# Fetching paged key and value caches by row gathers instead of one DMA for each page

**Profile.** One profiled execution on the slowest core, in us unless ns is written; L12 is line 12 of the kernel. 1 busy time (PEld: TensorE's weight loads), 2 busy tenths in 40 slices (PEclk: granted clock), 3 DMA queues, 4 the chain that ended last, 5 costly groups with the idle time before them and its releaser, 6 DMA issues.

```text
span 2095.3 us, 26096 instructions
## 1 busy us (share of the span) xinstructions
PE 1872.0 (89%) x9628; PEld 1571.3 (75%) x9628; DVE 1149.1 (55%) x1375; ACT 870.6 (42%) x987; POOL 190.7 (9%) x235
## 2 busy tenths in 40 slices
PE   6998669757998887899999989999999999997898
PEld 3998548645886666799799768867876886885798
DVE  4875335897851111122344337873885885885532
ACT  3332235445432222232132326753773773774432
POOL 1110112332321211100000000000000000000000
PEclk9999879878999887799999859997999999999999
DMA  7554213322445234347365517984995995996440
GB/s 209 133 137 115 71 51 94 88 62 79 131 142 138 89 103 132 94 127 258 123 179 144 153 41 274 366 285 145 367 366 162 364 371 188 333 366 204 141 126 26
DMA packets 389873, 365.41 MB, mean 174 GB/s; under 512 B 20804, under 2 KB 363892, under 8 KB 388664
## 3 DMA queue, kind: packets, MB, share of 16 engines
q1 hardware_dynamic: 381560, 345.03, 52.8%
q0 software_dynamic: 8192, 18.89, 3.0%
HBM read 353.15 MB, written 10.72 MB: 174 GB/s over the span
## 4 chain that ended last, share of the span: by engine, by line
PE 69%; DVE 10%; issue 9%; POOLq 9%; ACT 2%; DMA 1%; DVEq 0%; POOL 0%; SPq 0%; ACTq 0%
PE psum L1335 19%; PE psum L626 17%; POOLq L1183 8%; PE psum L643 8%; PE psum L699 5%; PE psum L1322 5%; PE psum L609 4%; PE psum L661 2%; PE psum L1263 2%; PE psum L575 1%; PE psum L692 1%; DVE arena L1980 1%; DVE arena L1978 1%; PE psum L1307 1%; ACT weights_high L1581 1%
## 5 line engine op out<-in xcount | busy, mean ns | idle before, releaser
L830 DVE TENSOR_TENSOR weights_low<-arena,weights_high 128x2048 fp32r<-128x2048 f32 x192 | 439.5, 2292 | 81.0 <-ACT weights_high L725 81.0
L1335 PE MATMUL psum<-input_high,weights_high 128*128 128x320 f32 x1264 | 414.9, 328 | 43.0 <-ACT arena L1644 23.8
L725 ACT ACTIVATE weights_high<-arena 128x2048 fp32r<-128x2048 f32 x192 | 367.3, 1916 | 90.6 <-PE psum L626 56.1
L1335 PE MATMUL psum<-input_low,weights_high 128*128 128x320 f32 x1264 | 403.8, 319 | 0.0
L1335 PE MATMUL psum<-input_high,weights_low 128*128 128x320 f32 x1264 | 403.3, 319 | 0.0
L1335 PEld LDWEIGHTS psum<-input_high,weights_high 128*128 128x128 f32 x1264 | 249.5, 197 | 59.7 <-ACT arena L1644 29.5
L1335 PEld LDWEIGHTS psum<-input_low,weights_high 128*128 128x128 f32 x1264 | 249.5, 197 | 1.2
L1335 PEld LDWEIGHTS psum<-input_high,weights_low 128*128 128x128 f32 x1264 | 248.5, 197 | 0.1
L1838 DVE TENSOR_TENSOR weights_low<-arena,weights_high 128x1024 fp32r<-128x1024 f32 x128 | 150.8, 1221 | 108.6 <-ACT weights_high L1581 108.5
L626 PE MATMUL psum<-weights_high,gathered_high 128*128 128x512 f32 x512 | 204.2, 399 | 0.0
L626 PE MATMUL psum<-weights_low,gathered_high 128*128 128x512 f32 x512 | 201.1, 393 | 0.0
(11 more groups left out here) (310 smaller groups left out, 2506.1 us busy)
## 6 DMA issues: line engine op xcount, KB each, us to landing
arena<-in_w SPq DMA_DIRECT2D x384, 512.0 KB, 7.5
arena<-in_w_in SPq DMA_DIRECT2D x64, 1024.0 KB, 5.7
arena<-in_w_out SPq DMA_DIRECT2D x16, 1024.0 KB, 5.9
arena<-in_w_ple_gate SPq DMA_DIRECT2D x16, 1024.0 KB, 6.9
arena<-in_cache_k POOLq DMA_DIRECT2D x64, 128.0 KB, 2.3
arena<-in_w_br_rnn SPq DMA_DIRECT2D x8, 1024.0 KB, 5.5
arena<-in_cache_v POOLq DMA_DIRECT2D x64, 128.0 KB, 2.3
arena<-in_w_br_attn SPq DMA_DIRECT2D x8, 1024.0 KB, 5.3
```

Source lines behind the costliest of these rows:

```text
L725: nc.scalar.activation(stage[m % STG][0][:], mslots[m % MRING], ACT.Identity).then_inc(s["high"], 1)
L830: v.tensor_tensor(lo[:], mslots[m % MRING], hi[:].bitcast(F32), ALU.subtract).then_inc(s["split"], 1)
L1335: last = mm(acc[0:m, 0:T], x[:, P * k:P * k + m], y[:], start=(k == 0 and n == 0), stop=(k == KD - 1 and n == 2))
```

**Old kernel.**

| what | value |
|---|---|
| runs (3) | 2078.87, 2090.53, 2116.27 us; median 2090.53 |
| profiled execution | span 2095.3 us from its first to its last instruction; no time beside this is listed for it |
| PE busy | 1872.0 us, 89% of the span |
| DVE, ACT, POOL busy | 1149.1, 870.6, 190.7 us |
| mean granted TensorE clock | 0.913 of full speed |
| DMA moved | 365.41 MB, 174 GB/s on average |

**Task.**

```python
def _sample_attention(q, k, v, qi, ki, wi, pos, cache_k, cache_v, cache_kidx, page_table):
    kidx_past = cache_kidx[page_table].reshape(b, past, IDX_DIM)     # 8 requests x 1024 x 64
    kidx_all = jnp.concatenate([kidx_past, ki], axis=1)
    ...
        rows = _take(page_table, pi // PAGE_SIZE) * PAGE_SIZE + pi % PAGE_SIZE
        k_sel = jnp.where(in_past, k_pool[rows], _take(k, ni))       # 4 heads x 64
        v_sel = jnp.where(in_past, v_pool[rows], _take(v, ni))

def _dsa_attend(q, qi, wi, qpos, kidx, gather_kv, topk):
    s = jnp.einsum('bthd,bsd->bths', qi, kidx) * (IDX_DIM ** -0.5)
    score = jnp.einsum('bths,bth->bts', jax.nn.relu(s), wi) * (N_IDX_HEADS ** -0.5)
    _, idx = lax.top_k(score, topk)                                  # ties go to the lower index
    prob = jax.nn.softmax(logits over the chosen keys)
```

**Modification.** The page table is loaded once, broadcast to all 128 partitions (one more DMA on SP near the start). DVE turns it into three lists of row numbers (seven small instructions after the 16 copies of x): each cached array is seen as rows of 8 index keys (2 KB), 4 keys (4 KB) or 8 values (8 KB), so that one request is 128, twice 128 and 128 rows, one row for each partition. POOL then issues one indirect DMA for the index keys of a request, one for each half of the keys, and one for the values: 8 + 16 + 8 = 32 gathers in place of 192 table reads and 192 DMAs. Bytes, buffers, waits before a load and the order of the loads stay.

A partition now holds 8 consecutive tokens, where it held one token of each of 8 pages. The transposed keys therefore come in another column order. The scores are put back into the natural order by the copy out of PSUM (same size, strided), and the selection mask is written in the new order (one DVE instruction of 64x1088 becomes 64x1024 with a stride and 64x64). PE's and ACT's instructions are the same in number, shape and order.

```diff
+    block[:, 0:NPG] = d[:, None] // 16 == np.arange(NPG)[None, :]
+    block[:, 8] = d % 16
...
+            sp.dma_start(pages_i[:], A["page_table"].rearrange("b g -> (b g)").partition_broadcast(P)
+                         ).then_inc(pages_in, 16)
...
-            def page(b, g):
-                return pool.value_load(A["page_table"][b:b + 1, g:g + 1], min_val=0, max_val=A["cache_k"].shape[1] - 1)
-
+            kidx_rows = A["cache_kidx"].rearrange("d n (s j) e -> (d n s) (j e)", s=16)
+            key_rows = A["cache_k"].rearrange("d n (s j) h e -> (d n s) (j h e)", s=32)
+            value_rows = A["cache_v"].rearrange("d n (s j) h e -> (d n s) (j h e)", s=16)
+
+            def gather(dst, rows, kind, b):
+                at = NB * kind + b
+                return pool.indirect_dma_start(dst, None, rows,
+                                               bass.IndirectOffsetOnAxis(ap=rows_i[:, at:at + 1], axis=0))
+
+            pool.wait_ge(rows_ready, 1)
...
                 for b2 in range(2):
-                    for g in range(NPG):
-                        r = page(2 * p + b2, g)
-                        pool.dma_start(kx_raw[:, p % 2, b2, g, :],
-                                       A["cache_kidx"][0, bass.ds(r, 1)].rearrange("a p d -> (a p) d")
-                                       ).then_inc(kx_in[p % 2], 16)
+                    at = 512 * (2 * (p % 2) + b2)
+                    gather(kraw[:, at:at + 512], kidx_rows, 0, 2 * p + b2).then_inc(kx_in[p % 2], 16)
...
-                for g in range(4 * hf, 4 * hf + 4):
-                    r = page(b, g)
-                    pool.dma_start(k_r[:, g, :],
-                                   A["cache_k"][0, bass.ds(r, 1)].rearrange("a p h d -> (a p) (h d)")
-                                   ).then_inc(k_in[hf], 16)
+                gather(kraw[:, 1024 * hf:1024 * (hf + 1)], key_rows, 1 + hf, b).then_inc(k_in[hf], 16)
...
-                for g in range(NPG):
-                    r = page(b, g)
-                    pool.dma_start(v_r[:, g, :], A["cache_v"][0, bass.ds(r, 1)].rearrange("a p h d -> (a p) (h d)")
-                                   ).then_inc(v_in, 16)
+                gather(vraw, value_rows, 0, b).then_inc(v_in, 16)
...
+            dve.wait_ge(pages_in, 16)
+            link(v.tensor_copy(pages_f[:], pages_i[:].rearrange("p (b g) -> p b g", b=NB)))
+            at = const_at["block"][0]
+            mine = const[:, at:at + NPG].rearrange("p (b g) -> p b g", b=1).broadcast_to((P, NB, NPG))
+            link(v.tensor_tensor(pages_f[:], pages_f[:], mine, ALU.mult))
+            link(v.tensor_reduce(rows_f[:, 0:NB], pages_f[:], AX_X, ALU.add))
+            for n, scale in enumerate((16.0, 32.0, 32.0)):
+                last = v.tensor_scalar(rows_f[:, NB * (n + 1):NB * (n + 2)], rows_f[:, 0:NB], scale,
+                                       const[:, at + NPG + n:at + NPG + n + 1], ALU.mult, ALU.add)
+            link(last)
+            v.tensor_copy(rows_i[:], rows_f[:, NB:4 * NB]).then_inc(rows_ready, 1)
...
+                    v.tensor_scalar(sc[:, 0:PAST].rearrange("s (j p) -> s j p", j=8),
+                                    gt[:, 0:PAST].rearrange("s (p j) -> s j p", j=8), BIG, -BIG, ALU.mult, ALU.add)
+                    v.tensor_scalar(sc[:, PAST:n], gt[:, PAST:n], BIG, -BIG, ALU.mult, ALU.add).then_inc(done, 1)
```

More of the change, by code:

```diff
@@ L106, in constants @@
     iota = np.tile(np.arange(1, P + 1, dtype=np.float32), (P, 1))
+    block = np.zeros((P, 16), np.float32)
+    block[:, 0:NPG] = d[:, None] // 16 == np.arange(NPG)[None, :]
+    block[:, 8] = d % 16
+    block[:, 9] = 2 * (d % 16)
+    block[:, 10] = 2 * (d % 16) + 1
     parts = [("cos", cos), ("sin", sin), ("rot", rot), ("bones", bones), ("ones", ones), ("ident", ident),
-             ("utri", utri), ("tri", tri), ("trib", trib), ("e8", e8), ("mpair", mpair.reshape(P, -1)),
+             ("block", block), ("utri", utri), ("tri", tri), ("trib", trib), ("e8", e8), ("mpair", mpair.reshape(P, -1)),
              ("nk", nk), ("nkb", nkb), ("rep", rep.reshape(P, -1)), ("iota", iota)]
@@ L380, in build_program @@
         vec = take(NV)
-        epsc = take(1)
         rstd = take(T)
@@ L423, in build_program @@
         m8 = take(8)
+        rows_f = take(4 * NB)
+        pages_f = take(NB * NPG).rearrange("p (b g) -> p b g", b=NB)
+        pages_i, rows_i = (nc.alloc_sbuf_tensor_at(name, [P, n], I32, offset=base + 4 * at) for name, n, at in (
+            ("pages", NB * NPG, top[0]), ("page_rows", 3 * NB, top[0] + NB * NPG)))
+        take(NB * NPG + 3 * NB)
         vec_raw = probT[:, 0:P]
@@ L458, in build_program @@
         v8 = take(24).rearrange("p (t n) -> p t n", t=3)
-        w4 = take(4)
+        w4_pc = take(8)
+        w4, pc = w4_pc[:, 0:4], w4_pc[:, 4:7]
         fl = take(32)
-        pc = take(3)
         gg = take(NE)
@@ L490, in build_program @@
         states_out = sem("states_out")
+        pages_in, rows_ready = sem("pages_in"), sem("page_rows_ready")
         kx_in = [sem("index_keys_in_0"), sem("index_keys_in_1")]
@@ L1399, in si_t @@
                 if c == 0:
-                    pe.wait_ge(kx_in[p % 2], 16 * 16 * (p // 2 + 1))
+                    pe.wait_ge(kx_in[p % 2], 16 * 2 * (p // 2 + 1))
                 n = 2 * p + c
@@ L1472, in sa_t @@
                 b, hp = divmod(x, 2)
-                pe.wait_ge(k_in[hp], 16 * 4 * (b + 1))
+                pe.wait_ge(k_in[hp], 16 * (b + 1))
                 if x == 0:
@@ L1516, in sa_v @@
                 pe.wait_ge(sa_pT, b + 1)
-                pe.wait_ge(v_in, 16 * NPG * (b + 1))
+                pe.wait_ge(v_in, 16 * (b + 1))
                 for j in range(2):
@@ L1911, in _, with select @@
                 v.tensor_copy(kout[0:n, tt, :], bank(6 + tt % 2)[0:n, 0:320]).then_inc(kout_cp, 1)
-            def select(sc, scr, n, k, thr, causal, done):
+            def select(sc, scr, n, k, thr, causal, done, split=False):
                 gt, eq, cum = scr
@@ L1925, in select @@
                     link(v.tensor_tensor(gt[:, n - P:n], gt[:, n - P:n], C("tri"), ALU.mult))
-                v.tensor_scalar(sc, gt, BIG, -BIG, ALU.mult, ALU.add).then_inc(done, 1)
+                if split:
+                    v.tensor_scalar(sc[:, 0:PAST].rearrange("s (j p) -> s j p", j=8),
+                                    gt[:, 0:PAST].rearrange("s (p j) -> s j p", j=8), BIG, -BIG, ALU.mult, ALU.add)
+                    v.tensor_scalar(sc[:, PAST:n], gt[:, PAST:n], BIG, -BIG, ALU.mult, ALU.add).then_inc(done, 1)
+                else:
+                    v.tensor_scalar(sc, gt, BIG, -BIG, ALU.mult, ALU.add).then_inc(done, 1)
             def pi(qt):
@@ L1969, in sc @@
                 dve.wait_ge(si_wmm, 12)
-                v.tensor_copy(score[0:NS, 0:PAST], psum[0:NS, 5:7, :].rearrange("p a b -> p (a b)"))
+                v.tensor_copy(score[0:NS, 0:PAST].rearrange("s (p j) -> s j p", j=8),
+                              psum[0:NS, 5:7, :].rearrange("s a (j p) -> s (a j) p", j=4))
                 link(v.tensor_tensor(score[0:NS, PAST:KEYS], bank(7)[0:NS, 0:NS], C("nk")[0:NS], ALU.mult))
@@ L1984, in sel @@
                 select(score[0:NS, :], [work[0:NS, :], eqb[0:NS, :], prob[0:NS, :]], KEYS, TOPK_S, small[0:NS, 31:32],
-                       False, sbias_ready)
+                       False, sbias_ready, True)
                 dve.wait_ge(sbias_ready, 1)
```

**Forecast.** POOL's page-table reads, 2.47 us a page with issue, were taken to make PE wait in indexer and sample attention. Gains 76 + 39 + 2 less costs 2 gave 115 us: span 1980, median forecast 1976 us, own range 1955 to 2000.

**Effect.** Change in run time: -5.0%.

| | before | with the change |
|---|---|---|
| median of the runs | 2097.62 us (2078.87 to 2116.27, 4 runs) | 1982.12 us (1981.32 to 1992.51, 4 runs) |
| profiled execution, span | 2095.3 us | 1980.3 us (its own time: 1982.22 us) |
| mean granted clock | 0.913 | 0.951 |
| POOL busy | 190.7 us | 118.7 us |

The ratio is 0.9496, with a 95% interval of 0.9428 to 0.9563. Lines of the kernel have moved by 10 to 28: 1335 is now 1345, 1408 is 1418, 1483 is 1493, 1497 is 1507, 1522 is 1532, 2011 is 2039; the gathers are line 1201.

A forecast was written before the change was run, and what follows sets the result against it.

The forecast's parts named there:

- Sample attention: First to last logits: six windows shrink from 254.96 us to 178.9 without late pages, gaining 76.1 us, 45.5 of them waits.
- The free window: Sample attention, logits of request 0 to those of request 1: 29.81 us without page waits, taken as each window's cost.
- Indexer: Two PE waits for index keys go, 31.4 us, plus 5 and 3 us for work behind them: gain 39 us.
- Prompt attention: POOL's weight-tile subtraction goes earlier and holds another DVE instruction or none: gain 0 to 4.9 us, taken as 2.
- The held instruction: Prompt attention: a DVE instruction held 5.54 us by POOL's subtraction for a weight tile; it takes 0.69 us elsewhere.
- Prices of a gather: POOL's issue of one gather taken as 2 us, between 0.54 and 19.8; landing of 1 MB taken as 6 us.
- the cover: Sample attention: 26.0 us from the value buffer being free to its next use; hides values that land after 8 us.
- Costs at the front: Seven small linked DVE instructions for row numbers, on the path before the first weight tile: cost 1.5 us.
- The score copy: Strided copy of the scores out of PSUM: same elements, costed at nothing; DVE at worst a microsecond late.
- Bursts that hold up weights: Rival: gather bursts delay weight tiles in the sample attention, 40 us back in seven requests, 2016 us; chance 0.15.
- POOL still pacing: Rival: a gather costs 10 to 20 us, so sample attention and indexer gain little: 2014 to 2090 us; chance 0.09.
- Few DMA engines: Rival: gathers run on two DMA engines or fewer; with one, sample attention 343 us longer, about 2400 us; chance 0.06.

The follow-up runs named there:

- the run with 10 fills: Changed kernel, with POOL filling a dead area 10 times before the value gather of each request but the first: 1989.0 us.

**Why the prediction was right, and where it was not.**

**The mechanism** was as forecast: register reads from HBM paced POOL, and POOL paced PE at two places. Without reads and without gathers the sample attention comes out the same (205.05 us), and the indexer a little shorter still (86.8 us against 89.4), so the number and size of the DMAs had no part in the price.

**Sample attention**, forecast 76.1 us, measured 79.6. All seven windows are free now, as forecast; three of them take 28.62 us and not 29.81, and the fill between the attention steps is not quite the same (176 matmul records in one of 28.62, 160 in one of 29.81). One of the three:

```profile
634.81:663.43 28.62, 28.46 (x176) 23.68 (x175) 7.78 (x12) 11.79 (x17) 2.81 (x3) 1.00 0.58 190
```

The free window was a sound unit, slightly long.

**Indexer**, forecast 39, measured 35.8. The waits went as forecast. The estimate of 8 us for the clock behind them was too high: PE is busy 85.46 us before and 79.88 after, which is 5.6, and 1.1 of the waits' gain went to longer waits for ACT (7.5 us instead of 6.4). The clock of the stretch is 0.92 now and not 1.00.

**Prompt attention**, forecast 2 less 0.5 for the mask, measured 0.4. The held instruction of the earlier trace rows is free (at most 1.22 us), but POOL's earlier subtraction holds others. Groups of DVE there, before and after:

```profile
L2063 DVE COPY arena<-arena 128x8 f32<-128x8 f32 x6 | 7.3, 1223 | 0.2
L2062 DVE TENSOR_SCALAR arena<-arena 128x8 f32<-128x8 f32 x6 | 7.2, 1199 | 0.2
```

```profile
L2091 DVE COPY arena<-arena 128x8 f32<-128x8 f32 x6 | 9.4, 1572 | 0.2
L2090 DVE TENSOR_SCALAR arena<-arena 128x8 f32<-128x8 f32 x6 | 9.2, 1538 | 0.2
```

These two groups give back 4.1 us of the 4.8. The gathers' issues held nothing in the rows that test it: two are issued at 414.40 and 415.67 us, and the reciprocal that DVE starts at 415.71 takes 2.30 us, its mean. The Trainium skill (GPSIMD Engine Reference, Key points) names contention of GpSimd for SBUF with those VectorE instructions that have two SBUF inputs or run in a 2-port mode. The prediction let it hold for every DVE instruction beside a gather; the reciprocal, with one input, is no test of it. Two subtractions with two inputs are: DVE starts them at 39.31 us, with gathers issued at 39.16 and 40.42, and they take 2.37 us together, 1.22 being the mean of one. The rows agree with the rule for POOL's subtraction, which held an instruction with two inputs, and not for a gather's issue. (The prediction says that POOL's subtraction and DVE hold each other up; the rows show it for DVE alone, since POOL's two take 4.64 us there and 2.43 is the mean of one.)

**Prices of a gather.** Issue 0.94 to 1.01 us, where I took 2 between 0.54 and 19.8; landing of 1 MB 7.2 us, where I took 6 between 2.3 and 5.9, so the upper bound, a plain DMA of 1 MB, was too low. Neither reaches the time, since the cover of 27.8 us holds both; the run with 10 fills shows it. The Trainium skill (DMA: Bandwidth & Descriptors, Anatomy of one DMA) gives 2.0 us plus bytes over 436 GB/s for a DMA. For a page of 128 KB that is 2.3 us, which the earlier trace rows show; for a gather of 1 MB it is 4.4, and the trace has 7.2. The measurement decides: for a gather the rule is short by almost 3 us.

**Costs at the front**, forecast 1.5, measured 2.8. The seven instructions stand at 36.02 to 37.38 us on DVE's timeline, 1.4 us as forecast, and cost PE 0.92 us of it. The forecast had their path right; what it had not is the 2.57 us by which the copies of x end later, before the seven begin. Some of the sum is made up before the first `si_t`. Why the copies end later stays open. The score copy, forecast at nothing, went from 1.21 to 2.02 us; this lies within the 0.4 of the prompt attention.

**What the prediction left out** is that the change moves tiles in SBUF. That costs 14 us in the experts, and the sum came out at 1980 only since the profiled execution of before had a fall of the clock (13.6 us) which that of after had not. The forecast of 1976 us was right by its two large terms, whose errors of 3.5 and 3.2 us cancel, and lucky in the rest: a fall of the clock that was not in the sum paid for the moved tiles that were not in it either.

**The rivals.** Bursts that hold up weights: 1 MB more per request costs nothing. (The best slice of the earlier trace rows moved 371 GB/s, not the 366 of the prediction; nothing hangs on it.) POOL still pacing: three gathers issue in 2.8 us of a window. Few DMA engines: no gather lands later than 8.1 us.

**What to carry to other kernels.**

A queue that reads registers between its DMAs can set the pace although its busy share does not show it (9% here); price one item of it on the timeline, multiply by the items of a period, and compare that with a period that is free of waits. Both cures tried here that take the read from HBM out did it (gathers, or the table in SBUF and the same DMAs), since the loads stay inside their cover. Look at the whole trace afterwards, and compare stage by stage: the totals here mix the change with a clock that falls or not, and with tiles that had moved.

**Not expected of the hardware.**

- The place of tiles in SBUF sets the pace of a stream of matmuls that never waits: 16.57, 16.77, 16.92 or 17.00 us for one expert, up to 2.6%, by shifts of 32 and 64 bytes.
- A gather's issue does not depend on the size of its rows (2 to 8 KB), and its landing of 256 KB, 512 KB and 1 MB takes 5.9, 6.2 and 7.2 us, where a page of 128 KB takes 2.3.
- A read of one word into POOL's register takes 0.29 us from SBUF; from HBM it is two reads, 0.87 and 0.55 us.
- PE's clock falls at some changes of expert groups and not at others, in one execution too, 13 to 15 us each time.
